# Another schedule around the entry of a feed-forward stage, and the last output rows by one engine

**Trace summary.** The page is one execution under the profiler, slowest core; times in us unless marked ns, Lnnn a source line. Parts: engine busy times, 40 slices in busy tenths (PEclk is TensorE's granted clock), DMA queues, the critical chain, the costliest instruction groups (busy, mean ns, idle before and its releaser), DMA issues.

```text
span 1362.5 us, 24738 instructions
## 1 busy us (share of the span) xinstructions
PE 1331.4 (98%) x9003; PEld 1319.1 (97%) x9003; DVE 764.9 (56%) x1170; ACT 504.3 (37%) x730; POOL 118.2 (9%) x225
## 2 busy tenths in 40 slices
PE   6999999999989899999999999999999999999997
PEld 5999999999989899999999999999999999999995
DVE  6457755554469655544555554555555455656445
ACT  4333432234454333333333333333333333333653
POOL 4551000000035000000000000000000000000001
PEclk9999999999989999999999999999999999999998
DMA  9645355555553455456555545645544565554453
GB/s 240 171 134 145 106 148 153 154 143 144 149 157 93 135 143 154 126 149 181 141 142 154 144 128 148 181 138 154 154 135 129 149 173 154 154 151 128 122 153 100
DMA packets 379009, 199.57 MB, mean 146 GB/s; under 512 B 3924, under 2 KB 374592, under 8 KB 378968
## 3 DMA queue, kind: packets, MB, share of 16 engines
q1 hardware_dynamic: 378896, 198.83, 52.9%
q0 software_dynamic: 80, 0.31, 0.1%
HBM read 195.68 MB, written 3.56 MB: 146 GB/s over the span
## 4 chain that ended last, share of the span: by engine, by line
PE 93%; DVE 4%; POOL 2%; DMA 0%; ACT 0%; issue 0%; SPq 0%; DVEq 0%; ACTq 0%
PE mm L499 30%; PE mm L503 30%; PE mm L500 30%; POOL xT L1726 1%; DVE a_lo L1210 1%; PE tb L763 1%; DVE y_tok L1610 1%; DMA x_tok<-in_x_sample_dram 0%; PE tb L579 0%; DVE sq L1443 0%; POOL f L1730 0%; DVE w_lo L1149 0%; PE tb L659 0%; PE mm L806 0%; DVE acc L1443 0%
## 5 line engine op out<-in xcount | busy, mean ns | idle before, releaser
L499 PE MATMUL mm<-a_hi,w_hi 128*128 128x320 f32 x1888 | 587.6, 311 | 3.9 <-DVE w_lo L1161 3.9
L503 PE MATMUL mm<-a_lo,w_hi 128*128 128x320 f32 x1888 | 585.6, 310 | 2.8 <-DVE a_lo L1210 2.6
L500 PE MATMUL mm<-a_hi,w_lo 128*128 128x320 f32 x1888 | 584.5, 310 | 0.0
L863 ACT ACTIVATE w_hi<-raw 128x1024 fp32r (+3 forms) x384 | 352.9, 967 | 451.3 <-PE mm L503 436.4
L1161 DVE TENSOR_TENSOR w_lo<-raw,w_hi 128x1024 fp32r<-128x1024 f32 (+1 forms) x380 | 415.3, 1134 | 126.9 <-ACT w_hi L863 126.8
L499 PEld LDWEIGHTS mm<-a_hi,w_hi 128*128 128x128 f32 x1888 | 355.4, 188 | 5.1 <-DVE w_lo L1161 4.1
L503 PEld LDWEIGHTS mm<-a_lo,w_hi 128*128 128x128 f32 x1888 | 355.5, 188 | 4.9 <-DVE a_lo L1210 4.9
L500 PEld LDWEIGHTS mm<-a_hi,w_lo 128*128 128x128 f32 x1888 | 355.5, 188 | 0.3
L503 PE MATMUL mm<-m_lo,w_hi 128*128 128x320 f32 x884 | 273.2, 309 | 0.0
L499 PE MATMUL mm<-h_hi,w_hi 128*128 128x320 f32 x660 | 205.7, 312 | 0.0
L500 PE MATMUL mm<-h_hi,w_lo 128*128 128x320 f32 x660 | 203.9, 309 | 0.0
(11 more groups left out here) (263 smaller groups left out, 904.5 us busy)
## 6 DMA issues: line engine op xcount, KB each, us to landing
raw<-in_ffn_up_dram SPq DMA_DIRECT2D x88, 1024.0 KB, 5.7
raw<-in_ffn_down_dram SPq DMA_DIRECT2D x60, 704.0 KB, 4.8
raw<-in_w_in_dram SPq DMA_DIRECT2D x34, 1024.0 KB, 5.7
raw<-in_w_out_dram SPq DMA_DIRECT2D x16, 1024.0 KB, 6.0
x_tok<-in_x_prompt_dram SPq DMA_DIRECT2D x4, 512.0 KB, 7.1
raw<-in_ffn_down_dram SPq DMA_DIRECT2D x2, 1024.0 KB, 5.1
out_dram<-y_tok SPq DMA_DIRECT2D x8, 256.0 KB
raw<-in_ffn_down_dram SPq DMA_DIRECT2D x1, 768.0 KB, 4.3
```

The source lines that it names most:

```text
L499: pe.matmul(out, whi[:, s], hi, start=start, stop=False)
L500: pe.matmul(out, wlo[:, s], hi, start=False, stop=False)
L503: return pe.matmul(out, whi[:, s], tile(lo, k), start=False, stop=stop)
L863: act.activation(w_hi[:, d:d + half], src, ACT.Copy).then_inc(w_hi_done, 1)
```

**Starting point.**

| what | value |
|---|---|
| time, median of 3 runs | 1365.1 us (1363.47 to 1365.62) |
| the profiled execution: time, span | 1364.26 us, 1362.5 us |
| TensorE matmul busy | 1331.4 us (98%) |
| VectorE, ScalarE, GpSimd busy | 56%, 37%, 9% |
| mean granted clock of TensorE | 0.992 |
| chain that ended last, by engine | PE 93%, DVE 4%, POOL 2% |
| mean DMA rate | 146 GB/s |

**Reference program.**

```python
mix = jnp.concatenate([ya, yb, yc], axis=-1) @ w_out
x = x + rmsnorm(mix, g_mix_post)
f, new_ffn = conv_ffn(rmsnorm(x, g_ffn_pre), ffn_prev, ffn_up, ffn_conv_w, ffn_conv_b, ffn_down)
x = x + rmsnorm(f, g_ffn_post)

def conv_ffn(x, prev, up, cw, cb, down):
    a = x @ up
    gate, val = jnp.split(a, 2, axis=-1)
    gc, new = causal_conv(gate, prev, cw)          # 3 taps
    h = jax.nn.gelu(gc + cb, approximate=True) * val
    return h @ down, new
```

**Patch.** At the entry, the sums of squares of the new x, which VectorE made by two reduces around a partial sum of GpSimd, are made by VectorE alone in halving additions (`fold`), and the weight splits stand in another order between them. Block 0 of the new x is added by VectorE. The fifth chunk, (q0 + 2, 0), gets a bank of its own (tb[4]); its sums of tokens and the spread of the factor move to its blocks 1 and 8, and three steps of the stage, not two, run in the early form, in which the splits of pair q0 + 3 are placed beside the second and the third step. TensorE gets three runs of matmuls (4, 10 and 9 of 320 columns) on weights that are there already; their result in tb[4] is not used. At the end of the kernel all 12 pieces of y are made by VectorE, and a copy of low rows goes from VectorE to ScalarE.

```diff
@@ -262,14 +261,13 @@
+        lows_out = sem("lows_out")
-        y_scaled = sem("y_scaled")
-        y_pool_done = sem("y_pool_done")
@@ -286,16 +284,12 @@
         X_TURNED = 1 + max(n for n, u in enumerate(UNITS) if u[1] == "x")
-        Y_POOL = [(0, 2), (1, 2), (0, 0), (2, 1)]
-        Y_ORDER = [(2, 2), (3, 2), (1, 0), (2, 0), (3, 0), (0, 1), (1, 1), (3, 1)]
-        LEAVING = [(2, 2), (0, 2), (3, 2), (1, 0), (1, 2), (2, 0), (3, 0), (0, 0), (0, 1), (1, 1),
-                   (2, 1), (3, 1)]
+        Y_ORDER = [(k4, TILES[x]) for x in range(3) for k4 in range(QD)]
 
         def tile(t, k, n=1):
             return t[:, k * T:(k + n) * T] if type(k) is int else t[:, bass.ds(k * T, n * T)]
 
         X_UNITS = 3 * (KD // 4)
-        MERGED = (4, 9)
         EARLY = 2
@@ -474,12 +468,10 @@
 
-            for k4, i in LEAVING:
-                done, n = (y_done, Y_ORDER.index((k4, i)) + 1) if (k4, i) in Y_ORDER else \
-                    (y_pool_done, Y_POOL.index((k4, i)) + 1)
+            for n, (k4, i) in enumerate(Y_ORDER):
                 t0, nt = TT[i]
                 cs = slice(k4 * 512, (k4 + 1) * 512)
-                sp.wait_ge(done, n)
+                sp.wait_ge(y_done, n + 1)
                 dst = y_prompt[0, t0:t0 + P, cs] if i < 2 else \
@@ -555,6 +547,11 @@
                     last.then_inc(total, 1)
+
+            def stay_warm(n):
+
+                for _ in range(n):
+                    pe.matmul(tb[4][:, 0:T], w_hi[:, 0:P], w_hi[:, 0:T], start=True, stop=True)
 
@@ -695,8 +692,12 @@
             chunk(C_FFN // 2 - 1, 1, m_hi, m_lo, READY, beside={12: [lambda: out_sums(acc)]}, w=out_w[1])
+            pe.wait_ge(w_lo_done, 2 * C_FFN + 2)
+            stay_warm(4)
             out_sums(sq)
+            stay_warm(10)
             spread_r(2)
+            stay_warm(9)
 
@@ -726,12 +727,15 @@
                         last.then_inc(used, 1)
-            chunk(q0 + 1, 1, a_hi, a_lo, order, beside={13: [lambda: token_sums(3)]}, bank=tb[3], w=up_w[1])
-            for e in range(2):
-                pe.wait_ge(drained[e], q0)
-                chunk(q0 + 2, e, a_hi, a_lo, order, beside={3: [lambda: spread_r(3)]} if e == 0 else None,
-                      bank=mm[e], hurry=(e == 0))
-            up_pairs(0, EARLY + 1)
+            chunk(q0 + 1, 1, a_hi, a_lo, order, bank=tb[3], w=up_w[1])
+            chunk(q0 + 2, 0, a_hi, a_lo, order, beside={1: [lambda: token_sums(3)], 8: [lambda: spread_r(3)]},
+                  bank=tb[4], hurry=True)
+            pe.wait_ge(drained[1], q0)
+            chunk(q0 + 2, 1, a_hi, a_lo, order, bank=mm[1], hurry=True)
+            pe.wait_ge(drained[0], q0)
+            chunk(q0 + 3, 0, a_hi, a_lo, order, bank=mm[0], hurry=True)
+            chunk(q0 + 3, 1, a_hi, a_lo, order)
+            up_pairs(0, EARLY + 2)
             down_pairs(0)
@@ -1002,15 +1006,17 @@
                     split_half(C_FFN + 3, (k - 10) // 3, up_w[1][0])
-            split_hi(C_FFN // 2 + EARLY, 0)
+            for e in range(2):
+                split_hi(C_FFN // 2 + EARLY, e)
             root(3)
-            split_hi(C_FFN // 2 + EARLY, 1)
             keep_r(3)
             act.preload_act_table(ACT.Gelu_apprx_tanh)
 
             def up_step(g, i, n, early=False, blocks=KD):
 
                 q = C_FFN // 2 + g * (PER_GROUP // 2) + i
+                if early and i:
+                    split_hi(C_FFN // 2 + EARLY + 1, i - 1)
                 if not early:
@@ -1112,17 +1118,14 @@
 
-            def scale_rows(n):
-
-                k4, i = Y_POOL[n]
-                nt, x = TT[i][1], TILES.index(i)
-                act.wait_ge(y_factors, x + 1)
-                act.activation(f_tok[3 * k4 + i][0:nt, :], f_tok[3 * k4 + i][0:nt, :], ACT.Copy,
-                               scale=cols[0:nt, 2, i:i + 1]).then_inc(y_scaled, 1)
-
-            up_step(0, 0, 0, early=True)
-            up_step(0, 1, 1, early=True)
-            up_steps(0, EARLY)
+            def copy_lows():
+
+                act.wait_ge(rows_done, 1)
+                act.activation(s_low[:, :], mm[0][TS:P, :], ACT.Copy).then_inc(lows_out, 1)
+
+            for i in range(EARLY + 1):
+                up_step(0, i, i, early=True)
+            up_steps(0, EARLY + 1)
             group(0, False)
@@ -1130,13 +1133,9 @@
             act.wait_ge(gain_b_in, 16)
-            square_rows(0)
-            square_rows(1)
-            scale_rows(0)
-            scale_rows(1)
-            scale_rows(2)
-            square_rows(2)
-            scale_rows(3)
+            copy_lows()
+            for x in range(3):
+                square_rows(x)
 
@@ -1422,6 +1421,11 @@
 
+            def add_x(k):
+
+                dve.wait_ge(f_scaled, k + 1)
+                dve.tensor_tensor(tile(xT, k), tile(xT, k), tile(f, k), ALU.add).then_inc(x1_done, 1)
+
             def x1_lo(k):
@@ -1432,28 +1436,29 @@
                     scale_out(k)
+                if k == 0:
+                    add_x(0)
                 if k >= AHEAD:
                     x1_lo(k - AHEAD)
                 if k == AHEAD + 4:
                     split_half(C_FFN + 2, 1, *up_w[0])
 
-            def sum_squares(dst, k0, n):
-
-                dve.wait_ge(squared, KD + k0 + n)
-                return dve.tensor_reduce(dst[:, :], tile(f, k0, n).rearrange("p (k t) -> p t k", k=n),
-                                         mybir.AxisListType.X, ALU.add)
+            def fold(n):
+
+                return dve.tensor_tensor(tile(f, 0, n), tile(f, 0, n), tile(f, n, n), ALU.add)
 
             q0 = C_FFN // 2
             dve.wait_ge(spread, 3)
             for h in range(2):
                 split_half(C_FFN + 3, h, *up_w[1])
-            step(sum_squares(acc, 0, MERGED[0]))
-            dve.wait_ge(merged, 1)
-            step(sum_squares(sq, MERGED[1], KD - MERGED[1]))
-            dve.tensor_tensor(acc[:, :], acc[:, :], sq[:, :], ALU.add).then_inc(summed, 1)
-            split_half(C_FFN + 4, 0, w_hi, w_lo)
+            dve.wait_ge(squared, 2 * KD)
+            step(fold(KD // 2))
+            for h in range(2):
+                split_half(C_FFN + 4, h, w_hi, w_lo)
+            step(fold(KD // 4))
+            step(fold(KD // 8))
+            dve.tensor_tensor(acc[:, :], tile(f, 0), tile(f, 1), ALU.add).then_inc(summed, 1)
             stats(3, D)
-            split_half(C_FFN + 4, 1, w_hi, w_lo)
             for h in range(2):
@@ -1465,7 +1470,7 @@
                 q = C_FFN // 2 + g * (PER_GROUP // 2) + i
-                gate_mm, val_mm = tb[2 * i:2 * i + 2] if early else mm
+                gate_mm, val_mm = (tb[0:4] + [tb[4], mm[1]])[2 * i:2 * i + 2] if early else mm
                 dve.wait_ge(used, 2 * q + 1)
@@ -1487,6 +1492,8 @@
                                          op0=ALU.mult, op1=ALU.add).then_inc(conv_done, 1)
+                if early and i:
+                    split_lo(C_FFN // 2 + EARLY + 1, i - 1)
                 if not early:
@@ -1557,9 +1564,9 @@
 
-            for i in range(EARLY):
+            for i in range(EARLY + 1):
                 up_step(0, i, i, early=True)
-            up_steps(0, EARLY)
+            up_steps(0, EARLY + 1)
             group(0, 0)
@@ -1612,8 +1619,7 @@
             dve.wait_ge(gain_b_in, 16)
-            dve.wait_ge(rows_done, 1)
-            step(dve.tensor_copy(s_low[:, :], mm[0][TS:P, :]))
+            dve.wait_ge(lows_out, 1)
             dve.tensor_tensor(f_tok[11][0:TS, :], mm[0][0:TS, :], s_low[:, :], ALU.add).then_inc(s_full, 1)
@@ -1622,11 +1628,11 @@
             factor_of(1)
-            leave(*Y_ORDER[0:5])
+            leave(*Y_ORDER[0:2 * QD])
             mean_of(2)
             gain_rows(2)
             factor_of(2)
-            leave(*Y_ORDER[5:])
+            leave(*Y_ORDER[2 * QD:])
 
@@ -1721,16 +1727,9 @@
 
-            for k in range(KD):
+            for k in range(1, KD):
                 pool.wait_ge(f_scaled, k + 1)
                 pool.tensor_tensor(tile(xT, k), tile(xT, k), tile(f, k), ALU.add).then_inc(x1_done, 1)
-            pool.wait_ge(squared, KD + MERGED[1] + 1)
-            total_block = tile(f, MERGED[1])
-            for k in range(*MERGED):
-                ins = pool.tensor_tensor(total_block, total_block, tile(f, k), ALU.add)
-                if k < MERGED[1] - 1:
-                    step(ins)
-            ins.then_inc(merged, 1)
             pool.wait_ge(summed, SUMMED[3])
@@ -1747,12 +1746,6 @@
 
-            pool.wait_ge(taken, len(UNITS))
-            for n, (k4, i) in enumerate(Y_POOL):
-                nt = TT[i][1]
-                piece = y_tok[0:nt, i, k4 * 512:(k4 + 1) * 512]
-                pool.wait_ge(y_scaled, n + 1)
-                pool.tensor_tensor(piece, piece, f_tok[3 * k4 + i][0:nt, :], ALU.add).then_inc(y_pool_done, 1)
             pool.wait_ge(hist_stored, 16)
```

More of the change, by code:

```diff
@@ L252, in hybrid_layer @@
         x1_done = sem("x1_done")
-        merged = sem("merged")
         f_zeroed = sem("f_zeroed")
```

**Predicted.** TensorE, busy 98% of the span, bounds the kernel. Sum: 3.9 + 1.7 + 0.6 + (1.4 + 0.3) - 0.7 + 0.8 = 8.0 us, 0.5 us kept back: 1365.1 - 7.5 = 1357.6 us, range 1355.8 to 1361.0.

**Outcome.** Change in run time: -0.46%.

The changed kernel took 1358.71 us (median of 7 runs, 1356.46 to 1360.41), the kernel before 1364.09 us (7 runs, 1363.47 to 1365.62): 5.4 us or 0.46% faster, ratio 0.9954 with a 95% interval of 0.9945 to 0.9964. In a later comparison, made with the last experiments, the same changed kernel took 1356.6 us beside 1364.54 us (ratio 0.9939, interval 0.9926 to 0.9953): 7.9 us faster. Both are faster; why they differ by 2.5 us is part of what follows.

The account below looks back on a forecast made before the run.

Parts of the forecast that it names:

- The wait of 3.9 us and 1.7 us of slow clock: Feed-forward entry: TensorE's 3.9 us wait for low weights of pair q0 + 3 and 1.7 us slow clock behind go.
- Folds in place of reduces, and the sums later: Feed-forward entry: folds add fewer columns than the reduces read, taking most of TensorE's 0.7 us wait for sums; 0.6 us.
- the first block of the new x 0.3 us earlier: Feed-forward entry: block 0 comes some 0.3 us earlier; less sure, since its low part comes no earlier.
- The reason given for the folds: Feed-forward entry: folds add fewer columns than the reduces read, the longest of which took 4.16 us.
- Spare matmuls keep the clock up: Feed-forward entry: matmuls on spare weights should keep the clock up across the first gap, worth about 1.4 us.
- New short waits: Feed-forward stage: waits for the bank mm1 at (q0 + 3, 1) and the pair behind it give back about 0.7 us.
- All pieces of y by VectorE: Kernel's end: last piece takes 0.7 us alone, not 1.75 us, while VectorE gets four more; about 0.8 us won.

**Why the prediction was right, and what it missed.**

The forecast was 1357.6 us, 7.5 us below the 1365.1 us first measured, within 1355.8 to 1361.0; measured were 1358.71 us, 5.4 us below the kernel before in the same comparison, and 1356.6 us, 7.9 us below it, in a second one. That both lie in the range is in part luck: by the traces the stages that the change touches gained 8.9 us where the terms promised 8.0 us, and the start of the kernel, which was in no term, took some of it away.

The main cause of the gain is that VectorE now makes the low halves of the weights of the fourth pair of chunks of the stage ahead of TensorE. Before, it made them inside the third step that empties the chunks, and TensorE waited 3.9 us for them, with a slow clock behind. With the third early step and the bank of its own put alone into the kernel before, the middle of the span (from the last square of the mix to the last group's first transposes) fell from 869.6 to 864.2 us and the time from 1364.5 to 1359.7 us. With this part alone taken out of the changed kernel, the middle grew from 862.0 to 869.1 us. Two traces of the same program, the kernel before, differ by 0.9 us in this stretch, so differences of that size between single traces are not certain.

Step by step:

- The wait of 3.9 us and 1.7 us of slow clock would go, 5.6 us: right, 5.4 us with this part alone (4.9 us by the medians). The first half of the new low weights is there at 446.1 us, 1.3 us ahead of TensorE, where the forecast said about a microsecond. The granted clock behind it went from 0.94 to 1.00 in the window from 440 to 470 us.
- Folds in place of reduces, and the sums later, 0.6 us, and the first block of the new x 0.3 us earlier: the kernel with all of the change but the spare matmuls had a middle of 863.6 us, 0.6 us below that with the early part alone. The sum of the two terms was 0.9 us; a difference of 0.3 us is within what two traces of one kernel differ by, and so, strictly, are the 0.6 us. What is clear is that TensorE waits 1.9 us in place of 2.2 us for the first block, the 0.3 us forecast. The 0.7 us wait for the sums is no fixed cost: a second trace of the kernel before does not show it. The reason given for the folds was wrong: they do not add fewer columns than the reduces read, but more (4800 against 3520), and yet they take 5.7 us with the last addition where the reduces and theirs took 7.2 us, since a fold cost 1.1 ns a column (2.82 us for 2560) and the longest reduce 1.9 ns (4.16 us for 2240). Besides, a split of weights beside GpSimd's partial sum had taken 3.72 us and takes 2.35 us without it. That VectorE is so much faster there brought TensorE no more than the above, because its wait for the sums was only 0.7 us.
- Spare matmuls keep the clock up, 1.4 us: right in kind, 1.6 us measured, in one trace of the changed kernel without them. Without the 23 matmuls, 22 matmuls of the next chunks took 6.1 us at a granted clock of 0.51, where the full clock needs 3.2 us (0.146 us each); with them the clock is 1.00. The Trainium skill, "TensorE: Matmul & The Clock Gate", Part 1, says that the throttled clock is the default and that activity releases it; the trace agrees, with 0.51 behind two gaps of 1.9 us, and 1.00 where they were filled.
- New short waits, for a bank that VectorE empties in its third step and for the pair behind it, would give back 0.7 us: this step failed. The changed kernel shows no wait of TensorE between the spread of the factor at 436.8 us and 475 us. VectorE has read that bank by 454.2 us, and TensorE begins to write it again at 454.5 us, so it is ahead by 0.3 us only.
- All pieces of y by VectorE, 0.8 us: the mechanism was right, the term too small. The end part alone brought 1.3 us (1363.25 against 1364.56 us, and 98.9 against 100.2 us in the trace). A piece took 0.73 us alone and 1.75 us where an addition of GpSimd of 1.74 us ran beside it. The prediction counted that only for the last piece, but two small operations of the second tile's factor also had been stretched to 1.05 and 1.21 us where 0.16 us is normal, and two pieces took 2.45 us in place of 1.42 us. Together that is 4.0 us less, and four more pieces at 0.67 us cost 2.7 us, which leaves the 1.3 us. The Trainium skill, "SBUF — State Buffer", Terms, calls the port pair that the two engines share an exclusive lock, held for a whole instruction; the trace agrees in that the two small operations end within 0.03 us of the end of a GpSimd addition, and the last piece 0.55 us behind one.
- The start of the kernel, up to the last square of the mix, was not in the sum at all, and that is where, as far as one pair of traces shows, the first comparison lost most of the difference between 8.9 us (middle and end) and 5.4 us. In its two traces the start took 392.7 us before and 396.4 us after, with the same program text. TensorE waited 2.6 us for the last of the small inputs, a wait that the kernel before's first trace does not have. When both were run again, the kernel before had 394.5 us and a wait of 1.6 us, the changed one 393.8 us and 0.5 us. Whether the changed kernel's start is about 1 us longer on average stays open.

The terms of the parts do not add up in any order. Folds, block 0 and spare matmuls are worth 2.2 us on top of the third early step (middle 862.0 against 864.2 us), and 0.5 us without it (869.1 against 869.6 us; 1362.78 us against 1363.25 us by the medians, both with the new end): TensorE then arrives earlier and waits 5.1 us in place of 3.9 us. It was no part of the prediction that the smaller terms hang on the large one.

**What to carry to other kernels.**

Where a wait of the busiest engine is on work that another engine does late in its own order, moving that work ahead can win both the wait and the slow clock behind it (here 5.4 us), and gains upstream of such a wait can count for little until it is gone (here 0.5 us, and 2.2 us once it was gone). Where gaps of TensorE can't be closed, fill them with matmuls on data that is already there, as long as these only take idle time, and look at the granted clock behind them. Before work is taken from VectorE to GpSimd, look at what VectorE's operations take while GpSimd runs: here 1.75 us in place of 0.73 us. If a gain is below the spread of the kernel's start, compare the stages between marks in the traces, not only the medians.

**What the runs showed of the hardware.**

The start of this kernel, with loads of about 12 MB in its first 60 us, took 392.1 to 396.4 us in eight traces. The program up to that mark is the same in all of them. The median time from issue to landing of the eight loads of x was 6.8 us in the shortest start and 8.2 us in the longest, but 8.2 us also in one of 394.5 us. TensorE's wait for the last of the small inputs goes with the start: none in the two shortest (392.1 and 392.7 us), 2.3 and 2.6 us in the two longest (395.7 and 396.4 us). What makes the loads slow in one execution and not in another no run here shows.

The middle, on the other hand, repeated to 0.1 us between two traces of the changed kernel, where the clock stays at 1.00 in that stage, but only to 0.9 us between two of the kernel before, where it falls twice.
